# Three fp32 products without use behind the spread of the root in a two-block transformer kernel

### What does this kernel compute?

```python
def rms_norm(x, g):
    xf = x.astype(jnp.float32)
    y = xf * lax.rsqrt(jnp.mean(xf * xf, axis=-1, keepdims=True) + NORM_EPS)
    return (y * g.astype(jnp.float32)).astype(x.dtype)

def swiglu(x, w_gate, w_up, w_down):
    return (jax.nn.silu(x @ w_gate) * (x @ w_up)) @ w_down

def first_block(x, norm_gains, ffn_w_gate, ...):
    for layer in range(DEPTH):          # DEPTH = 2
        g = norm_gains[layer]
        f = swiglu(rms_norm(x, g[0]), ffn_w_gate[layer, 0], ffn_w_up[layer, 0], ffn_w_down[layer, 0])
        x = x + 0.5 * rms_norm(f, g[1])                       # joint
        h = rms_norm(x, g[2])
        m = mixer_ab(h, ...) if layer % 2 == 0 else mixer_c(h, ...)
        x = x + rms_norm(m, g[3])                             # joint
        f = swiglu(rms_norm(x, g[4]), ffn_w_gate[layer, 1], ffn_w_up[layer, 1], ffn_w_down[layer, 1])
        x = x + 0.5 * rms_norm(f, g[5])                       # joint
    return x
```

### What does the change do?

Behind the spread of each joint, TensorE multiplies the 128x128 identity by the 128x512 constant `reset`, three times, all fp32, into the fourth bank of the slot of the joint's last panel. Nothing reads the result: the next writer of that bank is the first sum of squares of the next norm, on the same engine, which starts it afresh. The products wait for nothing of their own and signal nothing.

```diff
@@ -493,6 +493,8 @@
             token_sums(pe, sums, DT - 1, False, True).then_inc(S("post_sum"), 1)
             pe.wait_ge(S("post_recip"), m + 1)
             token_spread(pe, 4 * last.slot + 2, PST[:, 1, :]).then_inc(S("post_spread"), 1)
+            for _ in range(3):
+                pe.matmul(PS[:, 4 * last.slot + 3, :], ident, con("reset"), start=True, stop=True)
```

### What did one profiled run look like?

One profiled execution on the slowest core, in us unless ns is written; L12 is line 12 of the kernel. 1 busy time (PEld: TensorE's weight loads), 2 busy tenths in 40 slices (PEclk: granted clock), 3 DMA queues, 4 the chain that ended last, 5 costly groups with the idle time before them and its releaser, 6 DMA issues.

```text
span 3904.6 us, 55889 instructions
## 1 busy us (share of the span) xinstructions
PE 3641.9 (93%) x21848; PEld 3020.9 (77%) x21848; DVE 1937.2 (50%) x2760; ACT 1495.2 (38%) x2261; POOL 14.0 (0%) x34
## 2 busy tenths in 40 slices
PE   7999986799999999998999997989999979899998
PEld 6888765578887887996788886667788876687887
DVE  3442479644425443336544334446675344466763
ACT  3332431243323323336533233545443335454432
POOL 0000000000000000000000000000000000000000
PEclk9999996799999999999999999999999999999999
DMA  3223220022232233220122332012233320122232
GB/s 114 96 94 95 71 66 4 18 80 97 94 97 81 96 97 97 87 86 17 44 94 96 95 91 60 1 40 85 92 97 94 104 67 1 38 82 92 97 98 91
DMA packets 84261, 297.15 MB, mean 76 GB/s; under 512 B 9536, under 2 KB 9536, under 8 KB 83712
## 3 DMA queue, kind: packets, MB, share of 16 engines
q1 hardware_dynamic: 82512, 288.24, 23.1%
q0 software_dynamic: 1584, 6.56, 0.5%
HBM read 292.66 MB, written 2.10 MB: 75 GB/s over the span
## 4 chain that ended last, share of the span: by engine, by line
PE 87%; DVE 7%; ACT 3%; issue 2%; DMA 1%; SPq 0%; DVEq 0%; ACTq 0%
PE PS L253 21%; PE PS L244 21%; PE PS L245 21%; PE PS L834 3%; PE PS L854 3%; PE PS L330 2%; PE PS L331 2%; PE PS L333 2%; PE PS L364 2%; PE PS L843 2%; PE PS L276 1%; PE PS L1029 1%; PE PS L277 1%; DVE H_LO L437 1%; ACT WHI L216 1%
## 5 line engine op out<-in xcount | busy, mean ns | idle before, releaser
L244 PE MATMUL PS<-WK_R,WHI 128*128 128x512 f32 (+1 forms) x3712 | 1443.6, 390 | 12.2 <-ACT WK_R L582 9.7
L245 PE MATMUL PS<-WK_R,WLO 128*128 128x512 f32 (+1 forms) x3712 | 1438.8, 388 | 0.0
L220 DVE TENSOR_TENSOR WLO<-RAW,WHI 128x1024 fp32r<-128x1024 f32 x563 | 689.2, 1225 | 1268.1 <-ACT WHI L216 1265.1
L216 ACT ACTIVATE WHI<-RAW 128x1024 fp32r<-128x1024 f32 x563 | 596.1, 1059 | 1043.5 <-PE PS L253 838.3
L244 PEld LDWEIGHTS PS<-WK_R,WHI 128*128 128x128 f32 x3712 | 699.2, 188 | 166.1 <-issue 18.4
L245 PEld LDWEIGHTS PS<-WK_R,WLO 128*128 128x128 f32 x3712 | 699.4, 188 | 142.3 <-issue 0.7
L253 PE MATMUL PS<-H_LO,WHI 128*128 128x512 f32 x2712 | 683.1, 391 | 4.5 <-DVE H_LO L437 4.2
L253 PEld LDWEIGHTS PS<-H_LO,WHI 128*128 128x128 f32 x2712 | 508.2, 188 | 119.8 <-DVE H_LO L437 16.3
L253 PE MATMUL PS<-HID_LO,WHI 128*128 128x512 f32 x1056 | 263.2, 389 | 0.0
L253 PEld LDWEIGHTS PS<-HID_LO,WHI 128*128 128x128 f32 x1056 | 197.9, 188 | 40.9
L330 PE MATMUL PS<-WHI,WK_R 128*128 128x256 f32 (+1 forms) x736 | 191.9, 293 | 3.6 <-DVE WLO L220 3.6
(11 more groups left out here) (348 smaller groups left out, 3503.5 us busy)
## 6 DMA issues: line engine op xcount, KB each, us to landing
RAW<-in_ffn_gu SPq DMA_DIRECT2D x176, 512.0 KB, 3.4
RAW<-in_f_up SPq DMA_DIRECT2D x88, 512.0 KB, 3.6
RAW<-in_ffn_dn SPq DMA_DIRECT2D x64, 512.0 KB, 3.5
RAW<-in_c_in SPq DMA_DIRECT2D x32, 512.0 KB, 3.5
RAW<-in_f_dn SPq DMA_DIRECT2D x32, 512.0 KB, 3.5
RAW<-in_ffn_dn SPq DMA_DIRECT2D x32, 384.0 KB, 3.1
RAW<-in_a_in SPq DMA_DIRECT2D x22, 512.0 KB, 3.5
RAW<-in_b_out SPq DMA_DIRECT2D x16, 512.0 KB, 3.5
```

The lines of the kernel that those rows point to most:

```text
L216: nc.scalar.activation(WHI[:, slot, :], RAW[:, slot, :], ACT.Copy).then_inc(S("w_hi"), 1)
L220: nc.vector.tensor_tensor(WLO[:, slot, :], RAW[:, slot, :], WHI[:, slot, :].bitcast(F32), ALU.subtract).then_inc(S("w_lo"), 1)
L244: pe.matmul(o, WHI[:, slot, w], hi(k), start=(first and b_ == 0), stop=False)
L245: pe.matmul(o, WLO[:, slot, w], hi(k), start=False, stop=False)
```

### How long did it take before?

| | |
|---|---|
| median of 3 runs | 3901.07 us (3897.9 to 3912.89) |
| profiled execution, its own time | 3906.36 us |
| its span | 3904.6 us |
| TensorE matmul (PE) | 3641.9 us busy, 93% of the span |
| VectorE (DVE) | 1937.2 us, 50% |
| ScalarE (ACT) | 1495.2 us, 38% |
| mean granted TensorE clock | 0.964 |
| chain that ended last | PE 87%, DVE 7%, ACT 3%, issue 2%, DMA 1% |

### What happened to the run time?

Run time stayed within half a per cent, down by 0.21%.

| | before | with the change |
|---|---|---|
| median of 20 runs | 3905.73 us (3896.75 to 3912.89) | 3896.61 us (3892.78 to 3902.56) |
| ratio | | 0.9979, 95% interval 0.9972 to 0.9985 |
| span of the profiled execution | 3904.6 us | 3894.6 us |
| mean granted TensorE clock | 0.964 | 0.966 |

The kernel is faster by a fifth of a per cent: 0.0021 of 3905.73 is 8.2 us, between 5.9 and 10.9 us by the interval. The two medians lie 9.1 us apart, the two profiled executions 10.0 us.

The account below looks back on a forecast made before the run. The prediction took TensorE, busy for 93% of the span, as the bound. Returned clock of -10.2 us plus 0.6 us of lateness gave about -9.5 us, so 3892 us, between 3884 and 3903.

Parts of the forecast that it names:

- The forecast sum: Over the six joints: -10.2 us of clock returned plus 0.6 us of late products, about -9.5 us.
- the lost clock: Six stretches behind the joints' gaps: lost clock times length, 10.2 us, returned if a busy gap keeps the clock full.
- The lateness: Three products end about 0.1 us past each 2.83 us gap: 0.6 us in six joints, 2.5 us at worst.
- A product's price: Each 512-column fp32 product in the gap: 1.08 us from first start to last end, three at most 3.24 us.
- The level: Whole kernel with the change: 3892 us forecast, between 3884 and 3903.
- the distance: Whole kernel, change against before: about -9.5 us, a quarter of a per cent.
- The rival: Each joint: clock falls, products take 6.48 us, next tile 3.65 us late, 3923 us; slower by over 0.5% had chance 0.05.

### Why was the prediction right, and where two of its terms were off?

**What the change does.** Three products in the gap of each joint cost nothing there and give back the clock. Before the change TensorE idled 2.83 us at each of six joints, and in the 5.0 to 5.5 us behind the gap its granted clock was 0.50, 0.50, 1.00, 0.66, 0.66 and 0.69. With the three products the gap shows 0.25 us of idle, the clock is 1.00 behind all six, and the joints are 2.5, 2.4, 0.0, 1.6, 1.6 and 1.6 us shorter: 9.6 us, while the rest of the profiled span stayed the same within 0.4 us. By the times the kernel gained 0.21% (ratio 0.9979, 0.9972 to 0.9985), which is 5.9 to 10.9 us, and the 9.6 us of the joints lie in that range. The main cause is the clock: at the first joint the first tile behind the gap starts no earlier than before, and the loop behind it turns in 1.35 us in place of 2.55. The third joint, whose clock had held before, took 23.33 us before and 23.37 us with the products.

The two levels behind these means are 1.2 and 2.4 GHz; a stretch at 0.66 had part of its time at either. The Trainium skill's page "TensorE: Matmul & The Clock Gate" (Part 1: The HAM clock gate) says that the lower level is the default and that activity of the array releases it. The traces agree: only the runs with the gap filled (0.25 us of idle or none) show 1.00 at all six joints.

**It is the filling of the gap, and not products as such.** In the six traces the clock held behind all 14 gaps that the products filled, and fell behind 18 of the 22 of which 1.97 or 2.83 us stayed idle. The same three products put ahead of the wait for the reciprocal left the gap idle: the clock fell at four of six joints, the first tile came 1.74 us later, and the kernel was slower than before (1.0014, 1.0003 to 1.0025). One product left 1.97 us idle: the clock fell at five of six, and the joints gave 1.7 us. Products in the first two joints alone repaired these two joints (19.60 and 23.37 us, as with the change) and no other.

**The forecast sum.** The prediction took 10.2 us for the lost clock, by lost share times length of the stretches, and set 0.6 us against it for products that would end about 0.1 us late in each joint: -9.5 us, 3892 us. The joints gave 9.6 us. Two terms were off by 0.6 us each and cancelled, which is luck. The lateness did not occur: the products overlap, three take 2.74 us from the first start to the last end and begin before the spread's last record has ended, and the first tile waits for ScalarE for another 0.25 us. And the lost clock was worth 9.6 us, not 10.2. A likely reason, argued and not shown, is that lost share times length counts every moment of a stretch as work, also the waits: at full clock TensorE is busy for 4.79 to 5.09 us of the windows of 5.0 and 5.1 us. The term also took the falls of one execution as typical, and they are not: with products in the first two joints alone, the third joint, its gap idle as before, lost the clock and with it 1.6 us that it had not lost in the kernel before.

A product's price can be read closer than by the 1.08 us of one product: six records in 2.74 us, each 0.593 us long by itself, start 0.43 us apart ((2.74 - 0.593) / 5), so a product of two records takes 0.86 us of TensorE. The Trainium skill's page "FP8 and Floating Point Precision" (TensorE Precision Notes) says that true fp32 takes four passes through the array; an estimate from that and 512 columns at 2.4 GHz is 0.85 us, and the trace agrees with 0.86 us.

**The level.** The median was forecast from three runs of before (3901.07 us); over 20 runs before is 3905.73 us, and 3896.61 us with the change. The level of before was forecast 4.7 us too low; the distance carried the forecast, 9.1 us foreseen and 9.1 us between the medians.

**The rival.** The prediction's way to a slower end was that the products run at half clock and hold the next tile back by 3.65 us in each joint. Their records are 592 to 596 ns long in all 36 cases, at full clock, and nothing was held back. That products which reach past the gap are paid for is shown by six of them: every joint then takes 2.0 to 2.1 us more than with three.

**What stays open.** The kernel before took between 3890 and 3914 us in 35 executions, more of a scatter than this gain, and part of it lies outside the joints, where the six traces spent 3745.0 to 3760.9 us. In them the stretches between joints 2 and 3, 3 and 4, and 5 and 6, and the feed-forward phases of the second block, where the mean clock is 1.00, agree within 0.2 us. Where the clock falls, at means of 0.82 to 0.98, they do not: the first mixer took 380.6 to 384.1 us, the stretch between joints 4 and 5 349.1 to 352.1 us, the second block's hybrid mixers 305.4 to 310.0 us, one of its memory attentions 111.1 to 117.1 us. Over the 35 executions time and clock go together: those at a mean of 0.961 have spans of 3909.0 to 3911.8 us, those at 0.966 of 3888.6 to 3898.0 us. With six products the rest of the span was 13.9 us shorter than before: 1.6 us ahead of the first joint (where the traces of one product, of products in two joints and of products ahead of the spread are shorter too, by 1.4 to 2.1 us), 3.5 in the first mixer, 2.0 between joints 4 and 5, 6.7 behind the sixth joint. What decides when the clock falls in those phases, and whether the products have a hand in it, was not tried.

### What carries over to other kernels?

Where an engine's gap is set by others and cannot be shortened, look at the granted clock of the stretch behind it: the gap may cost twice, once as idle time and once as slow work. Work without use that fits into the gap was free here; size it from its start-to-start pace to end just before the engine is wanted, since too little (one product) left most of the loss and too much (six) cost 2.0 to 2.1 us at every joint. A gain of a few microseconds is best read from the stretch itself in several traces, since whole executions of this kernel scatter by more than the gain, and since the same gap loses the clock in one execution and keeps it in another.

### What did the runs show of the hardware that was not expected?

The same idle gap does not always cost the clock. At the third joint, behind the same 2.83 us of idle, the clock held at 1.00 in the kernel before and fell to 0.66 in the run with products in the first two joints alone; with the products ahead of the spread it held at joints 3 and 5 and fell to 0.50 at joints 4 and 6. The kernel before had shown 0.66 at joints 4 and 5 and 0.69 at joint 6. The Trainium skill's page "TensorE: Matmul & The Clock Gate" (Part 1: The HAM clock gate) says that the gate's look at activity runs freely and does not start with the kernel; these differences fit that, and no run here shows the gate itself. And 1.97 us of idle, with a product in front of it, still lost the clock at five of six joints.
